# Expert matrices in 8 KB runs, absent rows not gathered, and one low-part subtraction moved from GpSimd to VectorE

## The diff under test

Four things are changed, all of them for the experts:
1. The three expert matrices are laid out anew on the host (`by_partition` in `laid_out`): within each half the rows that one partition takes stand together, so that `expert_half` reads one run of 8 KB for each partition. Which row lies in which partition does not change.
2. `token_of` is first filled with T = 1280, which is no row of `h2`, in place of 0, and the gather is given `bounds_check=T - 1, oob_is_err=False`: places without a token are left out. The buffer `x` keeps there what it held.
3. The list of rows of job g+3 is loaded right after the gather of job g+2 (`load_index`), before the transposes of job g+2 have freed `x`; before, it was loaded after GpSimd's subtraction of the preceding job.
4. VectorE subtracts both halves of down, GpSimd none. TensorE and SyncE wait for VectorE's event for each half.

```diff
-    zeros = sb("zeros", [P, NE * T // P], I32)
+    nobody = sb("nobody", [P, NE * T // P], I32)
...
-            pool.memset(zeros[:, :], 0).then_inc(zeroed.sem, 1)
+            pool.memset(nobody[:, :], T).then_inc(marked.sem, 1)
...
-    return w[l, e, half * rows:(half + 1) * rows, :].rearrange("o (k p) n -> p (o k) n", p=P)
+    return w[l, e, half * rows:(half + 1) * rows, :].rearrange("o (p k) n -> p (o k n)", p=P)
...
-        if n == DOWN and half == 1:
-            eng.wait_ge(w_lo_pool.sem, w_lo_pool.done(g))
-        elif n == DOWN:
-            eng.wait_ge(w_lo[n].sem, w_lo[n].done(g))
-        else:
-            eng.wait_ge(w_lo[n].sem, w_lo[n].done(g * 2 + half))
+        eng.wait_ge(w_lo[n].sem, w_lo[n].done(g * 2 + half))
...
+            def load_index(g):
+                if later(g, 1):
+                    pool.wait_ge(x_in.sem, x_in.done(g - 1))
+                if isinstance(g, int):
+                    start = g * T
+                else:
+                    start = pool.value_load(starts[0:1, ds(g, 1)], min_val=0, max_val=NE * T - P)
+                pool.dma_start(index[:, :], scr["token_of"][ds(start, P), :]).then_inc(i_in.sem, 16)
+
             def gather(g):
...
                     pool.wait_ge(i_in.sem, i_in.done(g - 1))
+                if later(g, 1):
                     pool.wait_ge(xt.sem, xt.done(g - 1))
                 take_waits(pool, taken)
                 pool.indirect_dma_start(
                     out=x, out_offset=None, in_=scr["h2"],
-                    in_offset=bass.IndirectOffsetOnAxis(ap=index[:, :].bitcast(U32), axis=0)
-                ).then_inc(x_in.sem, 16)
+                    in_offset=bass.IndirectOffsetOnAxis(ap=index[:, :].bitcast(U32), axis=0),
+                    bounds_check=T - 1, oob_is_err=False).then_inc(x_in.sem, 16)
-
-            def rest_of_down(g):
-                pool.wait_ge(w_hi[DOWN].sem, w_hi[DOWN].done(g * 2 + 1))
-                take_waits(pool, taken)
-                pool.tensor_tensor(w[DOWN][:, 1, 1, :], raw[DOWN][:, 1, :], w[DOWN][:, 0, 1, :].bitcast(F32),
-                                   ALU.subtract).then_inc(w_lo_pool.sem, 1)
...
-            with pool.Fori(1, n_jobs - 2) as g:
+            with pool.Fori(1, n_jobs - 3) as g:
                 gather(g + 2)
-                rest_of_down(g)
-            rest_of_down(n_jobs - 2)
-            rest_of_down(n_jobs - 1)
+                load_index(g + 3)
+            gather(n_jobs - 1)
...
             def split(n, g):
-                for half in range(1 if n == DOWN else 2):
+                for half in range(2):
...
+    def by_partition(name):
+        w = np.asarray(inputs[name])
+        rows, n = w.shape[2:]
+        halves = w.reshape(DEPTH, NE, 2, rows // (2 * P), P, n).transpose(0, 1, 2, 4, 3, 5)
+        return np.ascontiguousarray(halves).reshape(DEPTH, NE, rows, n)
```

More of the change, by code:

```diff
@@ L2001, in output_and_route @@
     row_first = sb("row_first", [P, nq, 2], I32)
-    route_in, zeroed, filled = st.dma("routing_loaded"), st.event("zeros_ready"), st.pool_dma("token_of_cleared")
+    route_in, marked, filled = st.dma("routing_loaded"), st.event("nobody_ready"), st.pool_dma("token_of_marked")
     ready, ra, rb, lc2, bt, rk, tot, soft = (st.event(n) for n in (
@@ L2080, in body @@
                         scatter(t - 2)
-            pool.memset(zeros[:, :], 0).then_inc(zeroed.sem, 1)
-            pool.wait_ge(zeroed.sem, zeroed.done(0))
-            pool.dma_start(scr["token_of"].rearrange("(p j) o -> p (j o)", p=P), zeros[:, :]
+            pool.memset(nobody[:, :], T).then_inc(marked.sem, 1)
+            pool.wait_ge(marked.sem, marked.done(0))
+            pool.dma_start(scr["token_of"].rearrange("(p j) o -> p (j o)", p=P), nobody[:, :]
                            ).then_inc(filled.sem, 16)
@@ L2350, in run_experts @@
     w_hi, w_lo = ([st.event(f"{n}_{p}") for n in ("gate", "up", "down")] for p in ("hi", "lo"))
-    w_lo_pool = st.event("down_lo_by_pool")
     xt, xh, xl, gm, um, dm, sg, hm, ht, hh, hl, yd = (st.event(n) for n in (
@@ L2429, in gather @@
                     out=x, out_offset=None, in_=scr["h2"],
-                    in_offset=bass.IndirectOffsetOnAxis(ap=index[:, :].bitcast(U32), axis=0)
-                ).then_inc(x_in.sem, 16)
-            def rest_of_down(g):
-                pool.wait_ge(w_hi[DOWN].sem, w_hi[DOWN].done(g * 2 + 1))
-                take_waits(pool, taken)
-                pool.tensor_tensor(w[DOWN][:, 1, 1, :], raw[DOWN][:, 1, :], w[DOWN][:, 0, 1, :].bitcast(F32),
-                                   ALU.subtract).then_inc(w_lo_pool.sem, 1)
+                    in_offset=bass.IndirectOffsetOnAxis(ap=index[:, :].bitcast(U32), axis=0),
+                    bounds_check=T - 1, oob_is_err=False).then_inc(x_in.sem, 16)
             gather(0)
+            load_index(1)
             gather(1)
             n_jobs = load_count(pool)
+            load_index(2)
             gather(2)
-            rest_of_down(0)
-            with pool.Fori(1, n_jobs - 2) as g:
+            load_index(3)
+            with pool.Fori(1, n_jobs - 3) as g:
                 gather(g + 2)
-                rest_of_down(g)
-            rest_of_down(n_jobs - 2)
-            rest_of_down(n_jobs - 1)
+                load_index(g + 3)
+            gather(n_jobs - 1)
         @block.scalar
@@ L2710, in laid_out @@
     two = 2 * KD
-    return {"w_ada_rows0": np.concatenate([w_ada[0][two:], w_ada[1][:two]]), "w_ada_rows1": w_ada[1][two:],
+    def by_partition(name):
[3 more added lines that the diff above has]
+        return np.ascontiguousarray(halves).reshape(DEPTH, NE, rows, n)
+    return {"w_exp_gate": by_partition("w_exp_gate"), "w_exp_up": by_partition("w_exp_up"),
+            "w_exp_down": by_partition("w_exp_down"),
+            "w_ada_rows0": np.concatenate([w_ada[0][two:], w_ada[1][:two]]), "w_ada_rows1": w_ada[1][two:],
             "b_ada_columns0": np.concatenate([b_ada[0][two:], b_ada[1][:two]]).T, "b_ada_columns1": b_ada[1][two:].T,
```

## The program it belongs to

```python
def hier_moe(h, w_rg, w_re, w_gate, w_up, w_down):      # h: tokens x 1024
    ...                                                 # top-1 of 4 groups, then top-2 of its 8 experts
    flat_e = (g_idx[:, None] * EXPERTS_PER_GROUP + top_i).reshape(-1)
    order = jnp.argsort(flat_e)
    tok = order // TOP_K
    sizes = jnp.bincount(flat_e, length=N_EXPERTS)
    xs = h[tok]
    a = lax.ragged_dot(xs, w_gate, sizes)               # 1024 -> 512 for each of 32 experts
    u = lax.ragged_dot(xs, w_up, sizes)                 # 1024 -> 512
    y = lax.ragged_dot(jax.nn.silu(a) * u, w_down, sizes)   # 512 -> 1024
    y = y * w.reshape(-1)[order][:, None]
    return jax.ops.segment_sum(y, tok, num_segments=n)
```

## The kernel as it stood

| | |
|---|---|
| median of three runs | 4967.06 us |
| the profiled execution, its own time | 4959.98 us |
| its span in the trace | 4958.4 us |
| TensorE busy | 4499.1 us, 91% |
| VectorE, ScalarE, GpSimd busy | 3308.4, 2469.1, 1191.7 us |
| experts' job loop, layer 0 and layer 1 | some 1905 to 2561 us and 4202 to 4913 us of the span |
| loads of expert matrices | 438 of 1 MB (146 each of gate, up, down) |

### One profiled run, no edit

The page is one execution under the profiler, slowest core; times in us unless marked ns, Lnnn a source line. Parts: engine busy times, 40 slices in busy tenths (PEclk is TensorE's granted clock), DMA queues, the critical chain, the costliest instruction groups (busy, mean ns, idle before and its releaser), DMA issues. The chain is left out here.

```text
span 4958.4 us, 75902 instructions
## 1 busy us (share of the span) xinstructions
PE 4499.1 (91%) x25973; PEld 3781.2 (76%) x25973; DVE 3308.4 (67%) x5272; ACT 2469.1 (50%) x3056; POOL 1191.7 (24%) x919
## 2 busy tenths in 40 slices
PE   7999988899999897999957999999999987999995
PEld 4887877777878876877745878888877866877874
DVE  6653667676876568777767636677756437877776
ACT  3223555564233315777743226555633222777774
POOL 3650004400000012333334630053000001433333
PEclk8999999999999998999988999999999988999998
DMA  5645334264654567999995544253556345999998
GB/s 191 201 128 123 72 85 104 98 187 137 220 203 168 209 210 276 397 396 397 397 358 198 171 131 107 64 132 96 133 190 221 121 163 190 391 397 397 397 397 333
DMA packets 582021, 1088.92 MB, mean 220 GB/s; under 512 B 112100, under 2 KB 265604, under 8 KB 578776
## 3 DMA queue, kind: packets, MB, share of 16 engines
q1 hardware_dynamic: 532240, 919.40, 55.5%
q0 software_dynamic: 36208, 119.42, 6.6%
q10 hardware_dynamic: 13400, 47.85, 2.4%
HBM read 903.12 MB, written 183.43 MB: 219 GB/s over the span
## 5 line engine op out<-in xcount | busy, mean ns | idle before, releaser
L1817 PE MATMUL merge_acc<-ahead_wide,merge_w_split 128*128 128x512 f32 (+1 forms) x2880 | 627.4, 374 | 19.1 <-DMA ahead_wide<-hT 15.6
L1817 PEld LDWEIGHTS merge_acc<-ahead_wide,merge_w_split 128*128 128x128 f32 x2880 | 509.5, 192 | 111.5 <-issue 18.1
L2534 DVE TENSOR_TENSOR experts_w_gate<-experts_raw_gate,experts_w_gate 128x2048 fp32r<-128x2048 f32 x146 | 370.1, 2543 | 292.1 <-ACT experts_w_gate L2456 292.1
L665 PE MATMUL project_proj_acc<-ahead_wide,project_hT 128*128 128x512 f32 x2280 | 560.2, 398 | 1.4 <-DVE project_hT L516 0.7
L665 PEld LDWEIGHTS project_proj_acc<-ahead_wide,project_hT 128*128 128x128 f32 x2280 | 424.9, 190 | 91.5 <-DVE project_hT L516 5.0
L2436 POOL TENSOR_TENSOR experts_w_down<-experts_raw_down,experts_w_down 128x2048 fp32r<-128x2048 f32 x73 | 355.0, 4863 | 516.9 <-ACT experts_w_down L2456 516.9
L2580 PE MATMUL experts_gate_acc<-experts_w_gate,experts_rowsT 128*128 128x512 f32 x1752 | 422.7, 397 | 36.8 <-DVE experts_rowsT L2539 36.3
L981 DVE TENSOR_REDUCE attend_stat<-attend_scores 128x1 f32<-128x1280 f32 (+2 forms) x288 | 305.7, 1062 | 206.8 <-PE attend_scores L882 203.2
L2594 PE MATMUL experts_result_acc<-experts_w_down,experts_hiddenT 128*128 128x512 f32 x1752 | 423.4, 398 | 12.2 <-DVE experts_w_down L2534 12.2
L2580 PEld LDWEIGHTS experts_gate_acc<-experts_w_gate,experts_rowsT 128*128 128x128 f32 x1752 | 326.4, 190 | 118.0 <-issue 46.5
L2580 PE MATMUL experts_up_acc<-experts_w_up,experts_rowsT 128*128 128x512 f32 x1752 | 409.3, 390 | 0.0
(11 more groups left out here) (258 smaller groups left out, 8297.0 us busy)
## 6 DMA issues: line engine op xcount, KB each, us to landing
experts_raw_gate<-in_w_exp_gate_dram SPq DMA_DIRECT2D x146, 1024.0 KB, 14.0
experts_raw_up<-in_w_exp_up_dram SPq DMA_DIRECT2D x146, 1024.0 KB, 12.8
experts_raw_down<-in_w_exp_down_dram SPq DMA_DIRECT2D x146, 1024.0 KB
ahead_rows<-in_w_merge_dram SPq DMA_DIRECT2D x120, 768.0 KB, 6.4
merge_mod_w_ada<-in_w_ada_rows_dram POOLq DMA_DIRECT2D x80, 512.0 KB, 3.7
qk<-project_staged SPq DMA_DIRECT2D x74, 512.0 KB, 3.2
ye<-ahead_rows ACTq DMA_DIRECT2D x73, 512.0 KB, 6.4
attend_keys<-qk SPq DMA_DIRECT2D x96, 320.0 KB, 5.6
```

The source lines that it names most:

```text
L665: m = pe.matmul(acc[g % 2][:, :], hT[:, a, q * KP + k, t * P:(t + 1) * P], w_split[n % SLOTS][:, c, k, :], start=(q == 0 and i == 0 and k ...
L1817: m = pe.matmul(acc[:, b, 0:w], w_split[b][:, a, k, :], hT[:, x, k, 0:w], start=(i == 0 and k == 0), stop=(i == 2 and k == KD - 1))
L2534: dve.tensor_tensor(w[n][:, 1, half, :], raw[n][:, half, :], w[n][:, 0, half, :].bitcast(F32), ALU.subtract).then_inc(w_lo[n].sem, 1)
```

## Measured

The edit saved 0.6% of the run time.

The changed kernel takes **4930.57 us** (median of four runs, 4919.43 to 4955.67) against 4965.72 for the kernel before on the same chip (4963.56 to 4970.02): ratio 0.994, 95% interval 0.9922 to 0.9957. It is faster, by 35 us where 44 were forecast. The profiled execution is the longest of the four, 4955.67 us with a span of 4954.1, so what follows shows the fault at its largest.

What follows compares the result with a forecast made beforehand. DMA was taken to bound the later expert jobs, TensorE 0.76 us behind; at TensorE's 17.77 us per job the layers save 20.9 and 21.9 us, short waits about 1, in all 44: 4923 us, range 4908 to 4944.

Steps and rivals of the forecast that it cites:

- What bounds the kernel before: Expert loops: DMA bounds the later jobs at 18.53 us, TensorE 0.76 us behind at 17.77; no more can be won per job.
- the last rival: TensorE's clock gives way when it never waits, so 17.77 us would not hold; given no share of its own.
- Part 1: Matrix loads in 8 KB runs: 430 GB/s, a job's DMA 17.27 us, under TensorE's 17.77; nearly all of the 44 us.
- Part 2: Absent rows left out of the gather: 0 to 0.66 us of DMA per job, taken as 0.
- Part 3: Down's second half on VectorE: adds 2.284 us, VectorE's job 16.29 us, hidden by 1.48 us of idle time; cost nothing.
- Part 4: List ahead in GpSimd's loop: gather 7.0, list 5.0, register work 0.5, in all 12.5 us inside a job; nothing won.
- the third rival: GpSimd's gather and list slowed behind long packets: a job 26.3 us, 7.7 more for 71 jobs, some 5510 us; 4%.
- the second rival: A part of the gain: DMA or VectorE's chain holds the period between 17.85 and 18.35 us, 4928 to 4956; 11%.
- the signs of being wrong: 18.5 us with DMA full, waits for VectorE with loads landed early, or transposes of the rows waiting for the gather.
- The sum: Both layers' expert loops at 17.77 us per job save 20.9 and 21.9 us, first jobs' waits about 1: -44 us.

Runs made afterwards that it cites:

- experiment 11: Kernel before with one edit, the list a job ahead in a buffer of its own (short runs, all places gathered): 4961.68 us, ratio 0.9998.
- experiment 5: Changed kernel with two list buffers and the absent places gathered again (they read row 0): 4916.84 us, ratio 0.9907.
- experiment 10: Kernel before with two edits, 8 KB runs and the list a job ahead in a buffer of its own: 4917.94 us, ratio 0.9906.
- experiment 6: Changed kernel with two list buffers and the matrices in runs of 2 and 4 KB as before: 4945.51 us, ratio 0.9961.
- experiment 1: Changed kernel with the next list loaded into a second buffer and copied to the gather's once the gather before has landed: 4919.88 us, ratio 0.9906.
- experiment 4: Kernel before with the 8 KB runs alone: 4981.01 us, ratio 1.0034.
- experiment 2: Changed kernel with the absent rows gathered (list filled with 0, no bound on the gather): 4961.12 us, ratio 0.9991.
- experiment 12: Changed kernel with two list buffers, runs of 2 and 4 KB and a gather bound of 0, so only token 0's row is read: 4913.7 us, ratio 0.9899.
- experiment 7: Changed kernel with two list buffers and GpSimd again subtracting the second half of down: 4916.37 us, ratio 0.9903.
- experiment 3: Changed kernel with the matrices in runs of 2 and 4 KB as before: 4943.77 us, ratio 0.9958.
- experiment 9: Changed kernel with ScalarE's result store held by an event until its second cast of down, single list buffer: 4914.09 us, ratio 0.9903.
- experiment 8: Changed kernel with the result store written after ScalarE's casts of down, without an event, so still issued before them: 4933.68 us, ratio 0.9934.

## Afterwards

### Why the prediction was right in its number and wrong in its cause, step by step

**What bounds the kernel before: right.** Two limits 0.76 us apart: every kernel with long runs that was free of the chain ran at 17.73 to 17.77 us (17.77 forecast), and none at less. Experiment 11 shows that the chain cost nothing before. TensorE's clock stood at 1.00 through 453 us of 453.00 us busy (experiment 5), so that the last rival had no effect.

**Part 1, "nearly all of it from part 1": right of DMA, wrong as a term of the sum.** The loads no longer bind: 414 GB/s in experiment 5, over the 397 of before, and no cast waits. That 17.27 us would be DMA's own period was not measured, for TensorE hides it. (The Trainium skill's figure of about 358 GB/s, "DMA: Bandwidth & Descriptors", section "Where 436 GB/s comes from", is exceeded here by more than before: 414 against 397.) But the term stood as if the long runs did only good. They also lengthen the gather's landing: with the run length as the only edit between them, from 8.7 us in experiment 11 to 10.6 in experiment 10, and early in layer 0 (1950 to 2035 us, jobs of 17.73 us in both) from 7.0 in experiment 6 to 8.3 in experiment 1; alone they cost 0.34%. Of the 44 us of the sum, experiments 10 and 11 give 43.7 to the long runs (4961.68 - 4917.94), on the condition that the chain is cut, and experiment 4 gives nothing without it.

**Part 2, took 0 of 0 to 0.66 us: right for the sum, missed for this kernel.** Free of the chain it is worth 0 (experiments 1 and 5). Where DMA bounds it is worth 16 us / 57 jobs = 0.28 us, between the ends. In the changed kernel it is worth 30 us (experiment 2; 25 by the ratios), where GpSimd's chain binds, which the step did not look at; why so much stays open. The Trainium skill's page "DMA: Bandwidth & Descriptors", section "The descriptor swizzle", gives partitions 64 to 127 to engines 8 to 15. Places left out at the end of a list would then relieve mostly those, and leave the other eight as full as before. Experiment 12, where the second half of the bytes brought more than the first (31 to 32 us against 16 to 18), agrees in direction; single engines were not seen.

**Part 3 (VectorE subtracts all of down, number 4 of the change), cost nothing: right.** Experiment 7, where undoing it changes nothing (4916.37 us).

**Part 4 (the list ahead, number 3 of the change), "nothing waits, nothing won", chain of 12.5 us: this step failed.** It took the landings of before, 7.0 and 5.0 us, as constants, though part 1 lengthens them, and so does an issue that VectorE holds (8.4 us in experiment 3, with short runs and an issue of some 1.9 us). The turn measured in the late order is 6.28 + 11.70 = 17.98 us. "Inside a job" is true only of the on-time order, some 15.2 us, and the 0.5 us of register work is 1 to 2 us between landing and the next list's issue. Nor is the list really ahead: with one buffer it cannot pass the gather.

**The rivals.** The third named this mechanism and its point of decision, 17.77 us. It took the chain for new ("must now be fetched after a gather"), but the list waited for the gather in the kernel before too. Its price of 7.7 us a job was far too high (measured: 17.98 - 17.73 = 0.25, and with jobs that fluctuate some 0.5), and so it was put on the other side of the result. Its own middle estimate of 15.9 us is near the on-time chain; what it lacked is that a late gather meets other work and lands later still. The time lies in the band of the second rival, a part of the gain, whose cause (DMA's or VectorE's chain) is not the one found. What was then measured, "transposes of the rows waiting for the gather", stood among the signs of being wrong, as the third rival's.

**The sum** of -44 us holds for the change with its chain cut or on time: -44 to -48 us in experiments 1, 5, 7, 9 and 10. The changed kernel gives 9 to 13 of them back to the chain. Its four runs spread over 36 us and those of experiment 9 over 4, as would follow if its loops stay in the late order for longer or shorter; only one run of it was traced. That so little was lost, and the time fell into the range, is luck: no step of the prediction bounds the loss, and in experiment 2 the same chain takes the whole gain.

### What to carry to other kernels

When a change makes transfers longer, reckon anew every small transfer that shares the queues, above all those in a chain through one buffer; a latency read from the profile before is no constant. A chain a little shorter than the period is not safe: look whether being late puts it beside other work that makes it longer, for then it stays late. Two edits that each win nothing alone (or lose) can be worth all of the gain together, so try the square, not the single edits.

### What the runs showed of the hardware

**GpSimd's issue of a gather stands still while VectorE, having begun before it, reads two operands from SBUF.** In the turn shown above VectorE's pair of subtractions ends at 2219.23 + 4.49 = 2223.72, and the issue of the gather at 2222.74 + 1.87 = 2224.61, 0.89 us later; in experiment 7 the pair ends at 2224.59 and the issue at 2225.52, 0.93 us later. Where VectorE subtracts with one operand from PSUM, as beside the gather at 2207.59 of experiment 1, the whole issue takes 1.05 us. It also takes only 1.02 us where the subtraction begins after it (experiment 8, gather at 4220.30, pair of up at 4220.52). The issue of the list, which reads no row numbers from SBUF, is not held: in experiment 9 it takes 0.57 us at 2215.69, in the midst of VectorE's pair for down (2213.68 to 2218.17). The Trainium skill's page "SBUF — State Buffer", section "Who interferes with whom", says that VectorE with two SBUF inputs contends with a GpSimd instruction that reads SBUF and not with one that only writes it; this trace agrees, with 0.9 us after the subtraction's end.

**ScalarE's DMA issue runs ahead of its own casts.** In experiment 8 a store that was written after two casts was issued before they began; only an event of the second cast (experiment 9) held it back.

**The share of the DMA engines does not tell who is bound.** It is 1.03 at 385 GB/s where loads are late (experiment 6) and 1.03 at 384 GB/s where TensorE never waits (experiment 12).
